# Attention values as the stationary operand in two column tiles of TensorE, with the result turned back by four transposes

## What was changed

The values become stationary (128 keys x 64, one key/value head in each half of the columns, so the results land on PSUM partitions 0 to 63 and 64 to 127), and the transposed probabilities of the four heads of that key/value head move, 512 columns. Four products replace sixteen. The result has head dimensions on the partitions: ScalarE copies it to `oT` (in the place of `at_n`), and behind the scores of the next tile four transposes put it back into bank 4 with queries on the partitions. VectorE now waits for these (`o_turned`). In the last tile no scores follow, and the transposes come straight behind the products. The loop of TensorE over pairs 1 and 2 is written out.

```diff
@@ buffers and semaphores
         at_sq = at_n
+        oT = at_n
+        oT_ready, o_turned = sem("oT_ready"), sem("o_turned")
@@ ScalarE, probs_out(t, k)
                 for q in range(4):
                     act.wait_ge(p_turned, t * 4 + (q + 1))
                     act.copy(pTs[:, 2 * q:2 * q + 2, :, :].rearrange("p a b c -> p (a b c)"), bank[:, 2 + q % 2, :]).then_inc(pT_ready, 1)
+                act.wait_ge(pv_done, t + 1)
+                act.copy(oT[:, :], bank[:, 4, :]).then_inc(oT_ready, 1)
@@ TensorE, weigh(t, k, between)
                 pe.wait_ge(pT_ready, t * 4 + 4)
-                for h in range(NH):
-                    g = h // 2 % 2
-                    for c in range(2):
-                        v = v_tok[:, t + c, g * HD:(g + 1) * HD] if isinstance(t, int) else \
-                            v_tok[:, :, :].rearrange("p b f -> p (b f)")[:, ds(t * P + (c * P + g * HD), HD)]
-                        mm = pe.matmul(bank[:, 4, h * HD:(h + 1) * HD], pTs[:, h, c, :], v, start=c == 0, stop=c == 1)
+                for c in range(2):
+                    for g in range(NKV):
+                        of_group = pTs[:, :, c, :].rearrange("p (a g j) q -> p g a j q", g=NKV, j=2)[:, g]
+                        mm = pe.matmul(bank[g * HD:(g + 1) * HD, 4, :], v_tok[:, t + c, g * HD:(g + 1) * HD], of_group,
+                                       start=c == 0, stop=c == 1)
                 mm.then_inc(pv_done, 1)
+
+            def turn_back(t):
+
+                pe.wait_ge(oT_ready, t + 1)
+                for a in range(2):
+                    for j in range(2):
+                        out = bank[:, 4, :].rearrange("p (a g j d) -> p a j g d", a=2, g=NKV, j=2)[:, a, j]
+                        mm = pe.transpose(out, oT[:, (2 * a + j) * P:(2 * a + j + 1) * P], ident[:, :])
+                mm.then_inc(o_turned, 1)
@@ TensorE, pair(i, last)
                 weigh(t0, 0)
                 scores(t0 + 1)
+                turn_back(t0)
                 if last:
...
                     weigh(t0 + 1, 1, lambda: conv_scales(i, t0 + 1, True))
+                    turn_back(t0 + 1)
                     return
...
                 weigh(t0 + 1, 1)
                 scores(t0 + 2)
+                turn_back(t0 + 1)
                 project(m + 2, 2)
                 turn_attention(t0 + 1)
@@ TensorE, the pairs
-            pair(0)
-            with pe.Fori(1, CC - 1) as i:
+            for i in range(CC - 1):
                 pair(i)
             pair(CC - 1, True)
@@ VectorE, norm_heads(t, k)
-                dve.wait_ge(pv_done, t + 1)
+                dve.wait_ge(o_turned, t + 1)
```

## The computation

```
def banded_window_attention(q, k, v, sinks):      # 8 heads of 64, 2 key/value heads, window 128
    qb = q.reshape(n, nb, BLOCK, N_KV_HEADS, GQA_GROUP, HEAD_DIM)
    # band(t): the block before and the block itself, 256 rows
    scores = einsum('...qkgd,...ckd->...kgqc', q, k) * (HEAD_DIM ** -0.5)
    scores = where(valid, scores, NEG_INF)
    m = maximum(scores.max(axis=-1, keepdims=True), sink)
    e = exp(scores - m)
    p = e / (e.sum(axis=-1, keepdims=True) + exp(sink - m))
    return einsum('...kgqc,...ckd->...qkgd', p, v)

# layer: proj = rmsnorm(x) @ w_in -> q | k | v | B | C | h
#        mixed = [group_rmsnorm(attn), group_rmsnorm(B * conv(C * h))]
#        x = x + mixed @ w_out ; x = x + hierarchical_moe(rmsnorm(x)) ; final rmsnorm
```

## Baseline

| | before |
|---|---|
| time, median of 3 | 806.42 us (805.49 to 813.39) |
| span of the profiled execution | 805.2 us |
| PE busy | 721.4 us (90%) |
| PEld busy | 632.3 us (79%) |
| DVE busy | 451.0 us (56%) |
| ACT busy | 311.8 us (39%) |
| POOL busy | 167.0 us (21%) |
| DMA | 110.74 MB, mean 138 GB/s |

### Its profile

How to read it: one execution, slowest core, us unless ns; L and a number is a source line. 1 busy time by engine, 2 the same in 40 slices (tenths; PEclk the granted TensorE clock), 3 DMA queues, 4 the chain that set the end, 5 groups by cost and what they waited for, 6 DMA issues and landing times. The chain is left out here.

```text
span 805.2 us, 13818 instructions
## 1 busy us (share of the span) xinstructions
PE 721.4 (90%) x4174; PEld 632.3 (79%) x4175; DVE 451.0 (56%) x646; ACT 311.8 (39%) x537; POOL 167.0 (21%) x194
## 2 busy tenths in 40 slices
PE   3899999899999999689999997889999999999940
PEld 2899998798998898687888865767778878777830
DVE  4521033753764753873533367758786686786415
ACT  5422112322431433441322213146665565675314
POOL 1130000011020020431000000123343333443323
PEclk9999999899999999979999999999999999999975
DMA  9611030000000100306353220358999779988239
GB/s 277 134 42 53 27 112 27 27 27 27 27 27 27 54 26 0 131 1 235 140 201 128 106 107 4 120 185 298 278 322 281 235 226 286 310 257 233 54 79 368
DMA packets 62089, 110.74 MB, mean 138 GB/s; under 512 B 21330, under 2 KB 37986, under 8 KB 62036
## 3 DMA queue, kind: packets, MB, share of 16 engines
q1 hardware_dynamic: 54420, 93.32, 34.2%
q0 software_dynamic: 7632, 16.93, 9.7%
HBM read 95.15 MB, written 27.00 MB: 152 GB/s over the span
## 5 line engine op out<-in xcount | busy, mean ns | idle before, releaser
L997 PE MATMUL banks<-b_xTh,b_wl 128*128 128x344 f32 x432 | 143.0, 331 | 5.3 <-DVE b_xTl L1371 4.9
L997 PE MATMUL banks<-b_xTl,b_wh 128*128 128x344 f32 x432 | 140.3, 325 | 0.0
L997 PE MATMUL banks<-b_xTh,b_wh 128*128 128x344 f32 x432 | 140.2, 325 | 0.0
L997 PE MATMUL banks<-b_eh,b_xgl 128*128 (+1 forms) x208 | 85.4, 410 | 7.1 <-DVE b_el L1649 4.9
L997 PEld LDWEIGHTS banks<-b_xTh,b_wl 128*128 128x128 f32 x432 | 83.3, 193 | 8.6 <-issue 8.0
L997 PEld LDWEIGHTS banks<-b_xTl,b_wh 128*128 128x128 f32 x432 | 83.3, 193 | 0.0
L997 PEld LDWEIGHTS banks<-b_xTh,b_wh 128*128 128x128 f32 x432 | 83.2, 193 | 0.0
L997 PE MATMUL banks<-b_el,b_xgh 128*128 (+1 forms) x208 | 82.9, 399 | 0.0
L997 PE MATMUL banks<-b_eh,b_xgh 128*128 (+1 forms) x208 | 82.8, 398 | 0.0
L668 POOL DMA_INDIRECT sum_rows<-b_mixedT,b_sum_i x25 | 49.1, 1965 | 136.7 <-DVE b_mixedT L1853 113.1
L742 ACT COPY b_hcb<-banks 128x344 f32<-128x344 f32 x36 | 16.0, 445 | 138.9 <-PE banks L997 138.9
(11 more groups left out here) (307 smaller groups left out, 1382.2 us busy)
## 6 DMA issues: line engine op xcount, KB each, us to landing
b_w_raw<-in_w_gate_dram SPq DMA_DIRECT2D x32, 512.0 KB, 7.3
b_w_raw<-in_w_up_dram SPq DMA_DIRECT2D x16, 512.0 KB
b_junk<-in_w_up_dram SPq DMA_DIRECT2D x16, 512.0 KB, 6.1
b_gf<-in_w_down_dram SPq DMA_DIRECT2D x16, 512.0 KB, 5.7
b_mixedT<-in_w_down_dram SPq DMA_DIRECT2D x16, 512.0 KB, 6.9
b_w_raw<-in_w_in_dram SPq DMA_DIRECT2D x14, 512.0 KB, 4.0
b_x<-in_x_prompt_dram SPq DMA_DIRECT2D x8, 512.0 KB, 3.3
sum_rows<-b_x SPq DMA_DIRECT2D x8, 512.0 KB, 2.6
```

Of the source, the lines that this page charges most:

```text
L997: mm = pe.matmul(out, lhs[:, c, 0:n], rhs(c), start=c == 0 and x == 0, stop=c == chunks - 1 and x == 2)
```

## Measured

New time over old: 0.9859, so faster.

The changed kernel took 798.93 us (median of 4, 795.41 to 799.21) against 807.2 us for the kernel before on the same chips (median of 4). Its ratio to the kernel before is 0.9859, with a 95% interval of 0.9825 to 0.9893: 1.07 to 1.75% faster. Over all executions on record, 24 of the kernel before and 8 of the changed one, the medians are 808.5 and 799.2 us, 9.3 us apart.

The account below looks back on a forecast made before the run. The prediction took TensorE to bound the kernel where the change acts. Six tiles at -0.5 us each, plus 0.9 us in the last tile, gave -2.1 us: 804.3 us, range 800.5 to 811.

Parts of the forecast that it names:

- TensorE bounds the stretch, and what it saves there shows in the time: In the pairs TensorE is busy nearly all of each window at granted clock 1.00; what follows passes the saving on.
- The new products take 2.15 us, five steps of 0.43 us: Value products per tile: eight records of twice the scores' length, overlapping across column tiles, 2.15 us against sixteen products' 3.71.
- the scores' 2.00 us: Scores, 16 records of 256 columns in two row tiles: about nine steps of 0.21 us, neighbours in different tiles overlapping.
- The four transposes take 1.05 us: Turning the result back on TensorE, each tile: about 1.05 us added, as eight records of a transpose took.
- the net gain per tile: TensorE, each of six tiles: 0.5 us less after new products and transposes; ScalarE's copy, 0.59 us, hides behind scores.
- Six tiles pay in; in the seventh the gain drowns in a wait for VectorE: Six tiles gain 0.5 us each; in tile 6 TensorE waits 5.19 us for VectorE, so that gain drowns.
- VectorE's later start in the odd tiles is just covered: Odd tiles: VectorE starts 1.4 us later; exponentials have 2.3 us slack, 0.5 us of it lost to faster TensorE.
- The last tile costs 0.9 us more: Last tile: products 4.3 us, copy wait 0.9, transposes 2, against 6.93; output projection starts about 0.9 us later.
- The strongest way to the other side, column tiles that do not overlap, 815 us: Value products take eight steps, 3.5 us; six tiles cost 0.85 us more each, last some 3.5; slower over 1%: 0.11.

## Afterwards

### Why the kernel became faster than was predicted

The main cause of the gain: the weighted values take half as long on TensorE, and turning them back costs little. Sixteen products of 64 moving columns held TensorE 3.71 us a tile, with their 32 weight loads nearly back to back (3.65 us, one every 0.118 us); four products of 512 columns hold it 1.87 us, because the two column tiles work side by side, and four transposes add 0.45 us. That is 1.4 us a tile. It comes in full in four of the first six tiles and by half in the other two: 7.3 of the 8.6 us that the touched stretch lost in the profiles, where the whole time fell by 8.3 us (medians of 807.2 and 798.93). With four more products put into the changed kernel, all in one column tile and so without a neighbour in the other, the step from tile to tile grew by 3.40 us, so eight records in a row would take 3.4 us and not 1.87; without the overlap the change would have gained nothing (3.4 and 0.45 us against 3.71). The Trainium skill, page "TensorEngine Tiling (Array Packing)", section "Key Properties", says that different tiles can load weights and multiply in parallel; by these 0.43 us, for one record alone or for two in different column tiles, this case agrees.

Step by step, as the prediction had it:

- *TensorE bounds the stretch, and what it saves there shows in the time.* Right. The steps from tile to tile became shorter by 1.41 to 1.47 us wherever nothing else held it up.
- *The new products take 2.15 us, five steps of 0.43 us.* The step of 0.43 us was right, the number of steps was not. It took four, 1.72 us, and 0.15 us until the scores started: 1.87 us. The five came from the thought that only neighbours in the order overlap. With both products of one column tile put ahead of both of the other, they took the same 1.94 us busy and the loads still came in twos; the engine finds the other tile's work further ahead (the starts of records in the last section show it too). The same thought had been read out of the scores' 2.00 us, but their 16 records at 0.12 us fit the pace of weight loads just as well, and could not bear it.
- *The four transposes take 1.05 us.* This is the term that failed most. The row it was taken from, eight records in 1.04 us, is eight transposes, since a transpose stands in the trace as one record and a product as two. Half of the 16 transposes of a tile's probabilities are in that row. Done twice over, the four cost 0.44 to 0.46 us more a tile. So the net gain per tile was forecast at 0.5 us and is 1.4: 0.6 us of the difference from the transposes, 0.3 from the products.
- *Six tiles pay in; in the seventh the gain drowns in a wait for VectorE.* Right. TensorE's wait there went from 5.19 to 6.62 us, which takes up the tile's gain: from the start of tile 6's probability transposes to the end of that wait 14.32 us passed instead of 14.11. The stretch from tile 6 to the last tile's products grew by 0.45 us in the profiled pair, but lower clock is in it on both sides; the shortest seen are 31.28 us in the old form and 31.58 in the new.
- *VectorE's later start in the odd tiles is just covered.* Nearly, and by two misses that cancel. Counted from the start of a tile's value products, VectorE began 0.7 us later (4.56 us instead of 3.86), not 1.4; but TensorE came back 1.4 us sooner, not 0.5. The exponentials ended at 207.88 us, 0.17 us before TensorE wanted them at 208.05. But ScalarE had a weight cast of 1.04 us and copies of 0.77 us between them and the transposed probabilities, which it took only at 209.40. TensorE waited 0.95 us instead of 0.24 in two tiles (2 and 4), where the gain is 0.75 and 0.79 us. With the normalisation moved behind the next mask and maximum the wait was 0.24 us again in tile 2 and 0.59 us in tile 4. The slack should have been taken to ScalarE's next copy and not to the last exponential.
- *The last tile costs 0.9 us more.* The last tile took 1.7 us less in the profiled pair, and the clock made nearly all of that. The old form took 6.69 us from the values to the output projection at a granted clock of 0.50, the lower level of 1.2 GHz; the same old form in the kernel with only the loop written out took 5.07 us at full clock, and the new form 4.98. At full clock the last tile is about even, so the 0.9 us did not come there either; the new form wholly at the lower level was not seen. The prediction took the clock of one execution for a property of the tile. Runs of the changed kernel show both: 4.98 us, and 6.05 us where the lower level fell into it.
- *The strongest way to the other side, column tiles that do not overlap, 815 us.* It did not happen. The kernel with four more products in one column tile shows the price of eight records without overlap: 3.4 us, where the prediction had 3.5.

Writing out the loop of TensorE had no part: alone it gave a ratio of 1.0009 (0.9979 to 1.0039).

The sum of what is shown: in the profiled pair, 7.3 us in six tiles, less 0.45 us behind the seventh, and 1.7 us in the last tile, by the clock. From the first tile's transposes to the output projection the old form took 206.3 and 206.6 us in two executions, the new one 197.8, 198.1 and 198.6 in three (one with its products in the other order), 7.7 to 8.8 us less; each holds some lower clock, in different places.

An estimate at equal clock adds up, for each form, the shortest time in which any execution passed each piece of this stretch (for the old form's first piece, of which no profile shows full clock throughout, the 35.00 us of the third): 203.4 us for the old form and 196.3 for the new. That is 7.2 us: 7.4 from six tiles, less 0.3 behind tile 6, and 0.1 in the last. It does not reach the near end of the interval of the ratio, whose 1.07 to 1.75% of 808 us are 8.6 to 14 us. So the cause is shown for some 7 us, and what the measured time gains beyond them is open.

The code ahead of the first tile ended between 153.2 and 157.6 us in the executions, and the code from the output projection to the last normalisation took 437.6 us before, 442.2 with the loop written out, 440.0 and 438.1 in the changed kernel, with lower clock granted in different places each time. Against that spread of 4 us no run here tells a second effect of the change from chance.

### What to carry to other kernels

When few columns move against a full stationary operand, the weight load can set the pace, as here with a 128x128 load every 0.118 us for 64 moving columns; swapping the operands pays if the small side then fills column tiles that run side by side, and if what turns the result back can hide behind work that is there anyway. Before pricing one operation by a row of another, count what one record is: here a product was two and a transpose one. Follow a delay to the next thing the delayed engine has to do for the bottleneck, and not only to the end of its own chain; and never take the clock of one execution for the tile's own.

### What the hardware showed beyond what was expected

Two f32 products of 128x64 stationary and 512 moving columns in different column tiles overlap whether they are neighbours in the order or two products apart: eight records in 1.87 us in either order, against 0.43 us for each record without a neighbour. The trace shows the products themselves out of order. With four more products of the left column tile put ahead of the real ones, one record of the real products (L1115) starts before the last added one (L1111), in this and in every other tile:

```profile
163.80 0.64 PE L1115 MATMUL banks<-b_pTs,b_v_tok 128*64 128x512 f32 x1
164.22 0.59 PE L1111 MATMUL banks<-b_pTs,b_v_tok 128*64 128x512 f32 x1
```

The Trainium skill, page "TensorE: Matmul & The Clock Gate", section "The mechanism", tells of a reorder window in which a load for a row group that does not conflict, or for the background weight buffer, is pulled ahead of products in flight, while the products keep their order. The loads in twos, every 0.43 us, agree with the pulling ahead, though here the two tiles share all rows and differ in their columns. The starts at 163.80 and 164.22 us do not agree with products in order, and the measurement decides.

Low clock fell differently into executions of the same stretch of code. The window from 355 to 365 us of the kernel before; behind its length stand the busy us (with instructions) of PE, PEld, DVE, ACT and POOL, then the granted clock, the DMA share and GB/s:

```profile
355.00:365.00 10.00, 10.00 (x44) 9.75 (x45) 6.57 (x10) 2.07 (x2) 0.00 (x0) 0.50 0.02 4
```

The same window of that kernel with only the loop written out:

```profile
355.00:365.00 10.00, 8.38 (x51) 7.48 (x52) 9.10 (x14) 2.16 (x3) 0.97 (x1) 0.84 0.41 129
```

The granted clock over the window was 0.50 in one and 0.84 in the other (1.00 over the last tile's own stretch, 356.25 to 361.32 us); the last tile's thirty-two product records took 6.93 us in the first and 3.68 us in the second.
